# The output projection of a hybrid decoder layer moved from 512-token tiles to 1,024-token tiles

**Profiler page.** How to read it: one execution, slowest core, us unless ns; L and a number is a source line. 1 busy time by engine, 2 the same in 40 slices (tenths; PEclk the granted TensorE clock), 3 DMA queues, 4 the chain that set the end, 5 groups by cost and what they waited for, 6 DMA issues and landing times.

```text
span 3853.5 us, 49858 instructions; the slowest of 8 cores (3810.7 to 3853.5 us)
## 1 busy us (share of the span) xinstructions
PE 3644.9 (95%) x18824; PEld 1725.3 (45%) x18824; DVE 1422.7 (37%) x2157; ACT 985.1 (26%) x1543; POOL 254.8 (7%) x417
## 2 busy tenths in 40 slices
PE   6979989998999998999969999999999999999999
PEld 3434434543445443455424444444444444444444
DVE  4362233443424433233324444441212555554001
ACT  2421024420345303465102222221001222222000
POOL 0011000010000100000100000000000000000000
PEclk9989999999999999999989999999999999999999
DMA  9939998489873798634984434345765434344564
GB/s 179 144 67 166 175 175 142 78 164 180 170 126 67 149 182 174 124 56 91 178 191 71 83 70 84 68 86 126 174 154 104 87 67 86 68 84 84 117 120 110
DMA packets 93113, 464.23 MB, mean 120 GB/s; under 512 B 10320, under 2 KB 10576, under 8 KB 45776
## 3 DMA queue, kind: packets, MB, share of 16 engines
q0 software_dynamic: 49536, 356.54, 54.5%
q1 hardware_dynamic: 43200, 104.29, 9.0%
q10 hardware_dynamic: 144, 0.22, 0.0%
HBM read 783.97 MB, written 33.55 MB: 212 GB/s over the span
## 4 chain that ended last, share of the span: by engine, by line
PE 82%; DMA 11%; DVE 3%; issue 2%; ACT 1%; POOL 0%; SPq 0%; DVEq 0%; ACTq 0%; POOLq 0%
PE ps L343 81%; DMA h_s<-sb_scr 3%; DMA sb_scr<-x 2%; DMA sb_big<-h_s 2%; DMA sb_wr<-w_b 1%; DVE sb_scr L349 1%; ACT sb_scr L346 1%; DMA sb_wr<-w_c 1%; DMA sb_scr<-h_s 1%; DMA sb_big<-x 1%; DVE sb_scr L358 1%; PE ps L393 0%; DMA sb_wr<-w_dn 0%; ACT sb_stg L346 0%; DVE ps L358 0%
## 5 line engine op out<-in xcount | busy, mean ns | idle before, releaser
L343 PE MATMUL ps<-sb_big,sb_wr 128*128 128x512 bf16 x10240 | 2278.8, 381 | 12.4 <-DMA sb_wr<-w_b 3.2
L343 PEld LDWEIGHTS ps<-sb_big,sb_wr 128*128 128x128 bf16 x10240 | 996.0, 98 | 1181.1 <-issue 38.2
L343 PE MATMUL ps<-sb_wr,sb_big 128*128 128x512 bf16 x4864 | 1084.9, 384 | 58.3 <-DVE sb_scr L358 42.0
L343 PEld LDWEIGHTS ps<-sb_wr,sb_big 128*128 128x128 bf16 x4864 | 476.1, 99 | 629.1 <-issue 86.6
L358 DVE SCALAR_TENSOR_TENSOR sb_scr<-ps,sb_pp,sb_scr 128x1023 f32<-128x1023 f32 x352 | 451.1, 1282 | 580.5 <-ACT sb_scr L346 561.6
L346 ACT ACTIVATE sb_scr<-ps,sb_pp 128x1024 f32<-128x1024 f32 x176 | 212.0, 1204 | 1069.2 <-PE ps L343 898.0
L346 ACT ACTIVATE sb_scr<-ps 128x512 bf16<-128x512 f32 (+3 forms) x768 | 374.9, 545 | 292.4 <-PE ps L343 281.3
L349 DVE TENSOR_TENSOR sb_scr<-ps,sb_scr 128x512 f32<-128x512 f32 x64 | 43.9, 688 | 450.8 <-PE ps L343 449.6
L343 PE MATMUL ps<-sb_scr,sb_big 128*128 128x512 bf16 (+3 forms) x640 | 183.8, 351 | 18.4 <-ACT sb_scr L346 11.8
L343 PE MATMUL ps<-sb_big,sb_scr 128*128 128x129 bf16 x2176 | 177.8, 220 | 22.0 <-DVE sb_scr L349 20.7
L343 PEld LDWEIGHTS ps<-sb_big,sb_scr 128*128 128x128 bf16 x2176 | 145.8, 97 | 83.7 <-issue 34.1
(11 more groups left out here) (85 smaller groups left out, 1070.6 us busy)
## 6 DMA issues: line engine op xcount, KB each, us to landing
sb_wr<-w_c POOLq DMA_DIRECT2D x112, 1024.0 KB, 10.1
sb_wr<-w_up POOLq DMA_DIRECT2D x88, 1024.0 KB, 9.4
sb_wr<-w_t POOLq DMA_DIRECT2D x64, 1024.0 KB, 19.5
sb_wr<-w_dn POOLq DMA_DIRECT2D x40, 1024.0 KB, 10.6
sb_wr<-w_b POOLq DMA_DIRECT2D x32, 1024.0 KB, 10.2
sb_big<-x SPq DMA_DIRECT2D x16, 1024.0 KB, 14.9
sb_scr<-x SPq DMA_DIRECT2D x64, 256.0 KB, 16.6
h_s<-sb_scr SPq DMA_DIRECT2D x64, 256.0 KB, 7.9
```

Of the source, the lines that this page charges most:

```text
L343: S.add("pe", lambda e: e.matmul(out, lhsT=lhsT, rhs=rhs, start=start, stop=stop, **kw), reads=reads, writes=[PS(bank)])
```

**Old kernel.**

- time, median of 3 runs (lowest): 3852.12 us (3850.86)
- profiled execution: time / span of its slowest core: 3855.26 us / 3853.5 us
- spans of the 8 cores: 3810.7 to 3853.5 us
- TensorE busy, share of the span: 3644.9 us, 95%
- VectorE / ScalarE busy: 1422.7 us, 37% / 985.1 us, 26%
- mean granted TensorE clock: 0.982
- DMA queue of the weights (software) / of the rest: 54.5% / 9.0% of 16 engines' span
- from issue to landing, median: `w_t` slab (v, sv and `w_out`) / `w_up` slab: 19.5 us / 9.4 us

**Computes.**

```python
a = rms_norm(h, norm1_g[l])
z = a @ w_in[l]                                             # (B, S, 9216)
q, k, v, u, sv, gates = jnp.split(z, split_points, axis=-1)
...
o = diff_attention(q, k, v, lam)                            # 8 heads, causal
o = rms_norm(o, subln_g[l]) * (1.0 - lam_init)
att_branch = o.reshape(bsz, seq, ATT_WIDTH) @ w_att_out[l]  # 1024 -> 2048
sgu = spatial_gating(jax.nn.gelu(u, approximate=False), jax.nn.gelu(sv, approximate=False),
                     sgu_norm_g[l], sgu_norm_b[l], sgu_w[l], sgu_b[l])
sgu_branch = sgu @ w_sgu_out[l]                             # 1024 -> 2048
g_att, g_sgu = jnp.split(jax.nn.sigmoid(gates + b_gate[l]), N_BRANCHES, axis=-1)
h = h + (g_att * att_branch + g_sgu * sgu_branch) @ w_out[l]
c = rms_norm(h, norm2_g[l])
up = causal_dwconv(c @ w_up[l], conv_w[l], conv_b[l])       # (B, S, 2 * 5632)
gate_ff, val_ff = jnp.split(up, 2, axis=-1)
h = h + (jax.nn.gelu(gate_ff, approximate=False) * val_ff) @ w_down[l]
```

**Patch.**

`wo` leaves the mixer's tiles. `merge` stores its result to a new tensor in HBM, `m_s`, and is followed at once by the v projection of the next tile; the first norm's rows are computed in `merge` and its transposes are placed in `merge` and in the v projection (`next_hook`). The new `wo(t2)` runs ahead of each `up(t2)` over 1,024 tokens: it reads the merged tiles back into the place of K, loads x into SBUF in the place of the hidden activations, adds the projection to it there, stores h, and computes the second norm in its last column block from the h in SBUF, transposed into the place of the merged tiles. `up`'s first chains are reordered so that two of the norm's last transposes stand between them. `w_out` is read twice in place of four times. At the start of the program the order of the loads changes, the first weight slab waits for the first x rows, norm rows and transposes are interleaved with the first matmuls, and the constants of the spatial gating are computed later.

```diff
+    m_d = nc.dram_tensor("m_s", [NTILE, 128, 16, 512], BF16, kind="Internal").ap()
...
                 wplan(f"ga{2 * g + 1}", wc_d[13 + 2 * g, 0], 16, 256)
                 wplan(f"att{g}", wb_d[g, 0], 8, 512)
+        for t2 in range(2):
             for b in range(8):
                 wplan(f"wo{b}", wt_d[4 + b // 2, b % 2], 8, 512)
-        for t2 in range(2):
             for pr in range(22):
                 wplan(f"upg{pr}", wu_d[pr, 0], 16, 256)
                 wplan(f"upv{pr}", wu_d[22 + pr, 0], 16, 256)
...
+        def xs(b):
+            if b == 0:
+                return big[:, O_U:O_U + 4096].bitcast(F32), KB(O_U, 4096)
+            return scr[:, 0:4096].bitcast(F32), KS(0, 4096)
+
+        def rowbuf(c):
+            if c < 2:
+                return stgs(c)
+            o = 0 if c == 2 else TB_OFF
+            return scr[:, o:o + 2048], KS(o, 2048)
...
+        def norm_T(src, sk, hf, bank, dst, dk, gcol0):
             pv = ps[:, bank, :].bitcast(BF16)
+            for q in range(8):
+                kc = 8 * hf + q
+                S.add("pe", lambda e, q=q, kc=kc: e.transpose(out=pv[:, q * 128:(q + 1) * 128], in_=src[:, kc * 128:(kc + 1) * 128],
                                                              identity=cm[:, IDENT, :]),
+                      reads=sk + ["cm"], writes=[PS(bank)])
+            gb = pp[:, gcol0 + 8 * hf:gcol0 + 8 * hf + 8].unsqueeze(2).to_broadcast([128, 8, 128])
+            tt(dst, pv.rearrange("p (a b) -> p a b", a=8), gb, ALU.mult, [PS(bank), "pp"], dk)
+
+        def fT_dst(base, hf, t0):
+            o = base + (t0 // 512) * 8192 + 8 * hf * 512
+            v = big[:, o:o + 4096].rearrange("p (a b) -> p a b", a=8)[:, :, t0 % 512:t0 % 512 + 128]
+            return v, [k for q in range(8) for k in KB(o + q * 512 + t0 % 512, 128)]
...
             dma(t, x_d[c * 128:(c + 1) * 128, :], [], k, ("x0", c))
+            if c == 0:
+                dma(tff[:, 0:640], cmf_d, [], KS(TF_OFF, 1280), "c1")
...
+        hold[0] = x0(0)[1]
         wpump(1)
...
+        def T1(c, hf, sl=None):
+            src, sk = rowbuf(c) if sl is None else stgs(sl)
+            dst, dk = fT_dst(O_A, hf, c * 128)
+            norm_T(src, sk, hf, 6 + (c + hf) % 2, dst, dk, PP_N1G)
+        SL0 = (0, 1, 4, 5)
+        def rows0(c):
+            xt, xk = x0(c)
+            dst, dk = stgs(SL0[c])
+            norm_rows(xt, xk, dst, dk, c)
+        def first_hook(hf, c):
+            if hf == 0:
+                if c == 0:
+                    rows0(0)
+                    rows0(1)
+                T1(c, 0, SL0[c])
+                if c > 0:
+                    T1(c - 1, 1, SL0[c - 1])
+                if c < 2:
+                    rows0(c + 2)
+                if c == 1:
+                    dma(cst[:, 0:1024], wT_d, x0(3)[1], KB(O_TS, 2048), "c3")
+                    dma(cst[:, 1024:1280], lamb_d, [], KB(O_TS + 2048, 512), "c4")
+                    dma(b2[:].rearrange("p a b -> p (a b)"), bs_d, [], ["b2"], "c2")
+                    wpump()
+            elif c == 0:
+                T1(3, 1, SL0[3])
+        def next_hook(hf, c):
+            for a in {(0, 1): [(2, 0), (0, 1)], (0, 2): [(3, 0), (1, 1)], (0, 3): [(2, 1)], (1, 0): [(3, 1)]}.get((hf, c), []):
+                T1(*a)
...
-            for _ in tok_proj([("v0", "v1"), ("v2", "v3")], aT, ev_v, [0, 1, 2, 3] if ti == 0 else list(range(8)), before):
+            before = first_hook if ti == 0 else next_hook
+            for _ in tok_proj([("v0", "v1"), ("v2", "v3")], aT, ev_v, [0, 1, 2, 3], before):
...
                     tt(m, t, d, ALU.add, tk_ + dk, mk)
+                    if g == 3 and ti < NTILE - 1 and q % 2 == 1:
+                        T1(q // 2, 0)
                 wrel(n)
...
+                o = O_TS + 4 * g * 1024
+                dma(m_d[ti, :, 4 * g:4 * g + 4, :], big[:, o:o + 4096].rearrange("p (a b) -> p a b", a=4)[:, :, 0:512],
+                    KB(o, 4096), [("md", ti, g)], ("md", g))
...
         def side_norm1(ti):
             tok = 4 * ti
+            def load(c, b):
+                xt, xk = xs(b)
+                dma(xt, x_d[(tok + c) * 128:(tok + c + 1) * 128, :], [], xk, ("x", b))
+            def rows(c, b):
+                xt, xk = xs(b)
+                dst, dk = rowbuf(c)
+                norm_rows(xt, xk, dst, dk, c)
+            for i in range(16):
+                if i == 0:
+                    load(0, 0)
+                    load(3, 1)
+                elif i == 5:
+                    rows(0, 0)
+                    load(1, 0)
+                elif i == 6:
+                    rows(3, 1)
+                elif i == 9:
+                    rows(1, 0)
+                    load(2, 0)
+                elif i == 14:
+                    rows(2, 0)
                 yield 0
+        def hh(c, c0, n):
+            o = O_H + c * 4096 + 2 * c0
+            return big[:, o:o + 2 * n].bitcast(F32), KB(o, 2 * n)
+        def x_half(t2, c, hv, rd=()):
+            t, k = hh(c, hv * 1024, 1024)
+            rows = slice(t2 * T2 + c * 128, t2 * T2 + (c + 1) * 128)
+            dma(t, x_d[rows, hv * 1024:(hv + 1) * 1024], list(rd), k, ("xh", c, hv))
+        def m_load(t2, half):
+            o = O_K + half * 8192
+            dma(big[:, o:o + 8192], m_d[2 * t2 + half].rearrange("p a b -> p (a b)"), [("md", 2 * t2 + half, g) for g in range(4)], KB(o, 8192), ("ml", half))
+        def side_mix():
+            for i in range(16):
+                if i == 0:
+                    m_load(0, 0)
+                elif i in (2, 4, 6, 8):
+                    x_half(0, (i - 2) // 2, 0, ["avdone"])
+                elif i == 9:
+                    m_load(0, 1)
                 yield 0
+        O_H = 16384
...
-                merge(ti, side, last, 1)
-            wo(ti, [side, 0], nn, res)
+            merge(ti, side_norm1(ti + 1) if ti < NTILE - 1 else side_mix(), last)
...
+        def wo(t2):
+            def rows(c):
+                k = 64 + c
+                X = mybir.AxisListType.X
+                S.add("dve", lambda e: e.reduce_sum(out=col(stt, k), in_=stt[:, 4 * c:4 * c + 4], axis=X), reads=[("sq", c, b) for b in range(4)], writes=[("rs", c)])
+                tsc(col(stt, k), col(stt, k), 1.0 / D, EPS, ALU.mult, ALU.add, [("rs", c)], [("rs", c)])
+                rsq(col(stt, k), col(stt, k), 1, [("rs", c)], [("rs", c)])
+                t, tk_ = hh(c, 0, D)
+                dst, dk = stgs(c % 4)
+                act(dst, t, AF.Identity, tk_ + [("rs", c)], dk, scale=col(stt, k))
+            def T2n(c):
+                src, sk = stgs(c % 4)
+                for hf in range(2):
+                    dst, dk = fT_dst(O_K, hf, c * 128)
+                    norm_T(src, sk, hf, c, dst, dk, PP_N2G)
+            def evac(cb, c):
+                t, tk_ = hh(c, cb * 512, 512)
+                stto(t, ps[:, c, :], 0.5, t, ALU.mult, ALU.add, [PS(c)] + tk_, tk_)
+                i = 8 + (4 * c + cb) % 4
+                act(scr[:, i * 1024:i * 1024 + 512], t, AF.Square, tk_, KS(i * 1024, 512) + [("sq", c, cb)], accum_out=col(stt, 4 * c + cb))
+                if cb % 2 == 1:
+                    hv = cb // 2
+                    t, tk_ = hh(c, hv * 1024, 1024)
+                    rows_ = slice(t2 * T2 + c * 128, t2 * T2 + (c + 1) * 128)
+                    dma(h_d[rows_, hv * 1024:(hv + 1) * 1024], t, tk_, [("hd", 8 * t2 + c, hv)], ("hd", c, hv))
+            def group(cb, hf, c, wk, wv):
+                for k in range(8):
+                    kc = 8 * hf + k
+                    a, ak = cT(kc, c * 128, 128)
+                    mm(ps[:, c, :], a, wv[:, k, :], kc == 0, kc == 15, [wk] + ak, c)
+            for cb in range(4):
+                if cb < 3:
+                    for hf in range(2):
+                        n, wk, wv = wacq(f"wo{2 * cb + hf}")
+                        for c in range(8):
+                            group(cb, hf, c, wk, wv)
+                            if hf == 1:
+                                evac(cb, c)
+                            elif cb == 0:
+                                x_half(t2, c, 1)
+                        wrel(n)
+                else:
+                    n0, wk0, wv0 = wacq("wo6")
+                    n1, wk1, wv1 = wacq("wo7")
+                    for c in range(8):
+                        group(cb, 0, c, wk0, wv0)
+                        if c == 7:
+                            wrel(n0)
+                        group(cb, 1, c, wk1, wv1)
+                        evac(cb, c)
+                        rows(c)
+                        if c >= 2:
+                            T2n(c - 2)
+                    wrel(n1)
+            return [lambda: T2n(6), lambda: T2n(7)]
...
+                    if jj == 0:
+                        for kd in kinds:
+                            chain(kd, 0)
+                            pend.pop(0)()
+                    for kd in kinds:
+                        kind, wk, wv, chn, b0 = kd
```

(212 more changed lines are left out.)

6 lines of the change are left out of this document (removed).

**Effect.** Run time went down by 0.65%.

The changed kernel took 3833.49 us (median of 8 runs, 3829.32 at the lowest), the kernel before 3862.72 us (median of 8). The ratio is 0.9935, with a 95% interval of 0.9905 to 0.9964: faster by 0.65%, where 2.8% was forecast, and outside the range of 3,700 to 3,795 us. Ratios here leave out executions in which a die ran at a lower clock, so they aren't the quotients of the medians.

The account below looks back on a forecast made before the run. TensorE is busy for 95% of the span, so only its idle time and slower clock could be won. Gains of 99 + 20 + 5 less 15 us of new waits made 109 us: 3,743 us forecast, range 3,700 to 3,795.

Parts of the forecast that it names:

- What bounds the kernel: Whole kernel: TensorE is busy for 95% of the span, so only its idle time and slower clock can be won.
- The removed waits: Ends of the mixer's tiles: 3 x 18 us of waits, plus 45 us for h read back, go: 99 us.
- The new waits: Fuller merge (weights, next x, store of m) and new projection (loads x, stores h): 15 us of new waits allowed.
- The saturated merge: Saturated transfers move waits to v projections (3 x 18 us) and starve new projections of x (2 x 45): about 3,870 us.
- The clock: Slow matmuls after the waits at tile ends: about 20 us won, 3 x 4 and 8 after the longer waits.
- The start: Program start, where the norm's rows stood ahead of its scaling: about 5 of 10.9 us won.

**Why the prediction was wrong.**

The forecast was 3,743 us: 99 us of waits removed at the ends of the mixer's tiles, 20 us of slow clock and 5 us at the start won, 15 us of new waits allowed. The change measured 3833.49 us, a ratio of 0.9935 (0.9905 to 0.9964).

- **What bounds the kernel: right.** TensorE is busy for 95% of the span in both kernels, with 3644.9 and 3644.3 us of work, and only its waits and its clock were to be won.
- **The removed waits: right.** In the kernel before, the waits for evictions behind x and h and for late slabs of `w_t` had cost 52.1 us at the ends of tiles 1 to 3, and h read back 45.1 us at the end of tile 4: 97.2 us where 99 were forecast, of 108.7 us of waits in these stretches. None of them is in the profile after.
- **The new waits, allowed at 15 us: wrong, and the step that failed.** They came to 99.9 us: 34.5 us at the ends of tiles 1 to 3, 20.4 us ahead of the first new projection and 45.0 us in the two projections. I priced only the transfers and never read the order in which the new projection uses its PSUM banks.
- **The main cause: 45.0 us of waits in the second norm, and the slow clock behind them.** The new projection transposes each normed chunk in two halves through one PSUM bank, so that TensorE stands until VectorE has scaled the first half out, 16 times, for 1.5 to 4.1 us each. With the second half in the neighbouring bank and nothing else changed, 2.0 us of these waits were left, TensorE's busy time fell from 3644.3 to 3626.7 us for the same instructions, and the span of the profiled execution fell from 3833.8 to 3773.2 us (ratio to the kernel before 0.9808, 0.9727 to 0.9888). These 60.6 us are two thirds of the 90 us by which the forecast was missed. The kernel before had spread the second norm's transposes over other work, each group in another bank than the one ahead of it. The Trainium skill says, in "Perfetto Trace Analysis", section "Matmuls", that independent matmul groups should rotate through different PSUM banks, so that the eviction of one overlaps the next; the trace agrees for transposes, with these 45.0 and 2.0 us.
- **How one wait is made up.** With the one bank kept and the scaling put ahead of the norm's statistics in VectorE's queue, 25.4 of the 45.0 us stayed, and the kernel took 3805.83 us. So, while the bank is shared, 25.4 us are the scaling itself and 19.6 us the queue: VectorE stood at sums that waited for ScalarE. The second bank took away both parts with the queue in its old order.
- **The second cost: 20.4 us for the merged tile's way through HBM.** The read of the second tile was issued at the tenth of 16 steps of the last merge and landed 65.4 us later, among weights, x and stores at a DMA share of 1.01. Issued at the first step, the wait went, and 5.9 us of waits for x took its place; with the second bank as well, the early read shortened the profiled span by 13.9 us more. The times show less: with the bank it took most executions from 3774 to 3776 us down to 3767 us, some 8 us, and without the bank its ratio of 0.9906 (0.9867 to 0.9944) can't be told from the 0.9935 of the change. So the wait is shown, and its worth in time only roughly.
- **The saturated merge: the warned-of mechanism, at a smaller price.** The strongest case for no gain was that the transfers of the merge bring the same waits back, 18 us a tile and 45 us at each new projection, to about 3,870 us. The tiles' ends kept 34.5 us of waits in the traced execution: a rope table that took 49.67 us, a block of rows of x that took 30.39 us, and weight slabs late by 4.6 and 7.0 us. That these are the price of the fuller merge is argued from the chain of waits; no run takes them apart. In the projections transfers cost 20.4 us in the first and nothing in the second; the 45.0 us that made the outcome weren't transfers, since they went with the bank and nothing else changed, at a DMA share of 0.34 and 0.39 before that edit and 0.54 after it.
- **The clock, 20 us to be won: nothing came.** The same instructions kept TensorE busy for 3644.9 us before and 3644.3 us after: the old waits left with their slow matmuls, and the new waits brought as many. The two stretches of transposes ran at 0.92 and 0.89 of 2.4 GHz, and both at 1.00 with the second bank. The Trainium skill describes, in "TensorE: Matmul & The Clock Gate", section "A second HAM failure mode: psum-queue depth-cycling", another kernel in which short idle times between groups of matmuls let the clock fall and rise again. The trace agrees where the waits were 3 to 4 us; with waits of 1.6 us the clock stayed at 1.00.
- **The start, 5 us to be won: nothing came.** The first projection matmul ran at 23.6 us instead of 33.2, but the qk projection began at 68.47 us as before, at 68.46. The change holds the first weight slab until the first x rows are there, and TensorE waited 10.1 us for it. Another 9.8 us went to three groups of transposes that wait for VectorE; the program puts each of them on the bank of the eight transposes right ahead of it, as in the second norm. No run gave them another bank.

With both mends, the bank and the early read, the kernel took 3767.09 us (ratio 0.9756, 0.9733 to 0.9778), inside the forecast range and 24 us above the forecast: a gain of 2.4% where 2.8% was forecast. So most of the forecast gain was in the idea of the change, and two details of its making, the shared bank above all, held it back. The waits at the ends of tiles 1 to 3 and at the start, which no run touched, are still there.

**What to carry to other kernels.**

When work is moved to a stage of its own, price the new stage's own order as well as what leaves the old one: for each PSUM bank it uses, ask which engine has to empty it before TensorE can write there again, and what stands before that in the emptying engine's queue. A wait that repeats once per chunk (here 8 times per projection) shows this at a glance, and a free bank was enough to take it from 45.0 to 2.0 us. A transfer that goes out and comes back while the DMA engines are full should be issued as soon as its place in SBUF is free: here it took 65.4 us.

**What the runs showed of the hardware that was not expected.**

- In the second norm's transposes, waits of mostly 3 to 4 us between groups of some 5 us cost about 30% on top of themselves: by the means of the matmuls there (447, 449 and 431 ns, against 379 ns without the waits), 13 us beside 43.0 us of waits. With the waits at 1.6 us the granted clock there was 1.00.
- One 256 KB transfer (a rope table) took 49.67 us and one of 2 MB 65.4 us, over which the DMA engines were at a share of 1.02 and 1.01. The share alone does not tell how late a small transfer lands: at the end of the next tile the same table's load took 12.8 us, at a share of 0.98. What made the difference is open.
